# Two column groups of the last output product by seven half products, their operand sums on GpSimd

**Trace summary.** How to read it: one execution, slowest core, us unless ns; L and a number is a source line. 1 busy time by engine, 2 the same in 40 slices (tenths; PEclk the granted TensorE clock), 3 DMA queues, 4 the chain that set the end, 5 groups by cost and what they waited for, 6 DMA issues and landing times.

```text
span 2263.4 us, 26615 instructions
## 1 busy us (share of the span) xinstructions
PE 2250.8 (99%) x10619; PEld 1869.3 (83%) x10619; DVE 1675.2 (74%) x2026; ACT 1333.3 (59%) x1775; POOL 104.6 (5%) x138
## 2 busy tenths in 40 slices
PE   9999999999999999999999999999999999999998
PEld 7778888888888888888888888888888888888887
DVE  6676864887788788787878788788788775457664
ACT  6455444766666666666666666666666564444453
POOL 0000000000000000000000000000000010000000
PEclk9999999999999999999999999999999999999999
DMA  9454455899998998996578999889989645654343
GB/s 358 167 177 163 162 186 186 287 291 273 286 310 258 276 293 267 283 281 236 222 283 237 288 292 259 282 282 266 281 282 262 233 163 206 246 187 149 149 164 116
DMA packets 77148, 542.68 MB, mean 240 GB/s; under 512 B 8682, under 2 KB 9013, under 8 KB 13984
## 3 DMA queue, kind: packets, MB, share of 16 engines
q1 hardware_dynamic: 61568, 429.58, 50.4%
q0 software_dynamic: 15312, 111.28, 22.8%
q10 hardware_dynamic: 144, 0.12, 0.0%
HBM read 534.65 MB, written 6.29 MB: 239 GB/s over the span
## 4 chain that ended last, share of the span: by engine, by line
PE 97%; DVE 2%; ACT 0%; issue 0%; DMA 0%; ACTq 0%; POOLq 0%; POOL 0%; SPq 0%
PE P L360 94%; PE P L363 3%; DVE low L640 0%; DVE R_h L628 0%; DVE R_f L625 0%; DVE R_f_r L625 0%; DMA raw<-in_w_z 0%; DVE R_g L628 0%; DVE X L628 0%; ACT R_h L516 0%; ACT EV L547 0%; DVE st L628 0%; ACT R_g L564 0%; DVE R_f L722 0%; ACT X L516 0%
## 5 line engine op out<-in xcount | busy, mean ns | idle before, releaser
L640 DVE TENSOR_TENSOR low<-raw,hi 128x1024 fp32r<-128x1024 f32 (+3 forms) x694 | 813.0, 1200 | 291.6 <-ACT hi L521 286.9
L521 ACT ACTIVATE hi<-raw 128x1024 fp32r<-128x1024 f32 (+3 forms) x694 | 704.1, 1040 | 471.0 <-PE P L360 308.5
L360 PE MATMUL P<-hi,R_h 128*128 128x512 f32 (+2 forms) x2944 | 939.8, 391 | 1.7 <-DVE low L640 1.1
L360 PE MATMUL P<-hi,R_f_r 128*128 128x512 f32 x2480 | 791.5, 391 | 0.1
L360 PEld LDWEIGHTS P<-hi,R_h 128*128 128x128 f32 x2944 | 552.2, 188 | 117.8 <-issue 7.0
L360 PE MATMUL P<-low,R_h 128*128 128x512 f32 (+2 forms) x1472 | 570.0, 387 | 0.0
L360 PEld LDWEIGHTS P<-hi,R_f_r 128*128 128x128 f32 x2480 | 465.6, 188 | 96.4 <-DVE R_f_r L625 0.3
L360 PE MATMUL P<-low,R_f_r 128*128 128x512 f32 x1240 | 482.5, 389 | 0.0
L640 DVE TENSOR_TENSOR low<-R_f,hi 128x1024 fp32r<-128x1024 f32 x226 | 267.7, 1220 | 83.1 <-ACT hi L521 82.5
L360 PEld LDWEIGHTS P<-low,R_h 128*128 128x128 f32 x1472 | 276.7, 188 | 55.0 <-issue 2.4
L360 PEld LDWEIGHTS P<-low,R_f_r 128*128 128x128 f32 x1240 | 233.0, 188 | 47.0
(11 more groups left out here) (224 smaller groups left out, 1388.0 us busy)
## 6 DMA issues: line engine op xcount, KB each, us to landing
raw<-in_w_d SPq DMA_DIRECT2D x128, 1024.0 KB, 7.1
R_f<-in_w_u POOLq DMA_DIRECT2D x84, 1024.0 KB, 10.9
raw<-in_w_u SPq DMA_DIRECT2D x72, 1024.0 KB, 5.5
raw<-in_w_z SPq DMA_DIRECT2D x45, 1024.0 KB, 4.9
raw<-in_w_i SPq DMA_DIRECT2D x36, 1024.0 KB, 4.9
R_f<-in_w_u SPq DMA_DIRECT2D x28, 1024.0 KB, 7.0
X<-in_w_u SPq DMA_DIRECT2D x28, 1024.0 KB, 8.5
raw<-in_w_mo SPq DMA_DIRECT2D x16, 1024.0 KB, 4.8
```

What stands on the lines that cost most here:

```text
L360: return self.e.matmul(o, l, r, start=start, stop=stop, skip_group_check=True)
L521: self.e.activation(hi, raw, ACT.Copy).then_inc(*self.inc("high_made", ("high", k, d)))
L640: self.e.tensor_tensor(low, raw, hi.bitcast(f32), ALU.subtract).then_inc(*self.inc("low_made", *lows))
```

**Timings so far.**

| | us |
|---|---|
| median of 3 runs | 2265.93 (2265.4 to 2265.96) |
| span of the profiled execution | 2263.4 |
| TensorE busy | 2250.8 (99%) |
| VectorE busy | 1675.2 (74%) |
| ScalarE busy | 1333.3 (59%) |
| GpSimd busy | 104.6 (5%) |

**Reference program.**

```python
o = jnp.concatenate([o_mla, o_nsa, o_mem], axis=-1) @ w_out   # 256 x 2048 by 2048 x 2048
x = x + o
return x * rsqrt(mean(x * x, axis=-1) + EPS) * final_norm_g
```

**Change tried.** Column groups 0 and 1 of the last product are made together by seven half products, with plain tiles of groups 2 and 3 between them. With rows cut in two halves (top, bottom), the contraction in two halves of 8 blocks and the columns in groups 0 and 1, the products 1, 2 and 4 take blocks of the left operand as they are; products 5, 3, 6 and 7 take operand sums 1, 4, 2 and 3. The order on TensorE is: tile 0 of group 2, product 1, tile 1, product 2, tile 2, product 5, tile 3, product 3, tile 0 of group 3, product 6, tile 1, product 7, product 4, and then tiles 2 and 3 of group 3 in the order for the end. Each half product reads two weight tiles, half a tile's matmuls each.

The weights of products 1, 5, 6 and 4 are one chained pair of tiles, loaded after the head group `w_i7` and added to three times; product 7's is another pair, loaded by GpSimd (`third_load`) and added to once (`third_add`). The operand sums are made on GpSimd by the new `operand_sum_apart`, 3, 2, 2 and 3 additions for each of two halves of 128 x 512, and split by `plain_parts` as before. The memory of both is what the attention no longer uses. The steps are put in `later`, behind the two remaining pieces of the columns. Outputs of the products are copied out of PSUM or added to x as the scheme asks; each finished 128 x 512 piece of x gets its squares and its gain at once (`output_of`), in `group_out` too.

The core of the diff (`half_product` was moved out of the MLP and takes the weight name and a function for the operand):

```diff
+Z_BEFORE = {1: ((), ()), 2: ((1,), ()), 4: ((2,), (1,)), 3: ((4,), (2,))}
+CHAINED = "w_u0", "w_u1", "w_o2"
...
+    def operand_sum_apart(self, o, a, rest, ready, done):
+
+        self.wait_ge(ready)
+        for n, (q, op) in enumerate(rest):
+            if n:
+                self.wait_ge(self.own)
+            self.e.tensor_tensor(o, o if n else a, q, op).then_inc(*self.inc("pow_done", *([done] if n == len(rest) - 1 else [])))
...
     def link(mlp_, e, s, j, free):
-        w = a[f"w_u{mlp_}"]
+        w = a[CHAINED[mlp_]]
         if s < 3:
-            E.chain_add(j, m.chain[j], w[8 * e + CHAIN[s + 1] + j], free, ("chained", mlp_, e, s + 1, j))
+            E.chain_add(j, m.chains[mlp_][j], w[8 * e + CHAIN[s + 1] + j], free, ("chained", mlp_, e, s + 1, j))
+        elif mlp_ == 2:
+            return
...
     z_group("w_i7", 0, True)
+    for j in range(2):
+        E.chain_load(j, m.chains[2][j], a["w_o2"][j], [o_m[8 + h, t] for h in range(4) for t in range(2)], ("chained", 2, 0, 0, j))
...
+    def z_sum(n):
...
+        before = [z_made[p] for p in Z_BEFORE[n][0]] + [s_m["parts", p] for p in Z_BEFORE[n][1]] + [list(z_free)]
+        for half, q in enumerate(h4):
...
+            E.operand_sum_apart(z[n][:, q], first, rest, [list(o_cols[k] for k in range(16)), before], s_m[n][half])
...
+    def z_parts(n, *free):
+        s_m["parts", n] = plain_parts(m.ZH[n], m.ZL[n], m.Z_sum[n], [z_made[n], [o_m[12 + h, t] for h in range(4) for t in range(2)], list(free)])
+
+    def output_of(t, g):
+        xs = m.piece(t, g)
+        sums[g, t] = square_sum(xs, m.SUMA[:, t, g:g + 1], xo_m[t, g])
+        if g < 3:
+            ym[t, g] = mark("y")
+            E.times_row(xs, xs, m.R_g[:, 512 * g:512 * g + 512], [sums[g, t], gf_m], ym[t, g])
...
+    def second(b, done):
+        bank_free[b] = [onto_x(0, 0, P[b][:, :], done)]
+        output_of(0, 0)
...
+    def plain_tile(g, q, banks):
+        j, wh, wl = take("w_o2", 4 * g + q)
...
+        done = ("product", j, 1)
+        release(j, done, between=(lambda: group_out(g, banks, [done] * 2)) if q == 3 else None)
+        step()
+
+    def group_out(g, banks, done):
         for t in range(2):
...
+            bank_free[banks[t]] = [onto_x(t, g, P[banks[t]][:, :], done[t])]
+            output_of(t, g)
+
+    def half(n, b, tiles, end, onto=None):
+        if n in (1, 2, 4):
+            k0, rows = (0 if n == 1 else 8), (BOTTOM if n == 4 else TOP)
+            x, ready = lambda k: (oh[k0 + k][:, rows], ol[k0 + k][:, rows]), lambda k: o_cols[k0 + k]
+        else:
+            z = {5: 1, 3: 4, 6: 2, 7: 3}[n]
+            while ("parts", z) not in s_m:
+                step()
+            x, ready = lambda k: (m.ZH[z][:, k, :], m.ZL[z][:, k, :]), lambda k: s_m["parts", z]
+        half_product("w_o2", way[b], x, ready, tiles, end, onto)
...
+    later += [third_load, lambda: z_sum(1), lambda: z_parts(1), lambda: (z_sum(2), third_add()), lambda: z_parts(2),
+              lambda: z_sum(4), lambda: z_parts(4)]
+    straight = pair()
+    way = pair()
+    plain_tile(2, 0, straight)
+    half(1, 0, linked(0), first)
+    plain_tile(2, 1, straight)
+    half(2, 0, plain_of(2), second, ms[1])
+    plain_tile(2, 2, straight)
+    half(5, 1, linked(1), fifth)
+    later.extend([lambda: z_sum(3), lambda: z_parts(3, z_used[1])])
+    plain_tile(2, 3, straight)
+    half(3, 1, plain_of(6), third, ms[5])
+    plain_tile(3, 0, straight)
+    half(6, 0, linked(2), sixth)
+    plain_tile(3, 1, straight)
+    half(7, 0, linked(4), seventh)
+    half(4, 1, linked(3), fourth)
...
+    _, done = gemm("w_o2", oh, ol, o_cols, 16, 512, steps=1, tail=True, begun=(straight, 2, 12))
```

More of the change, by code:

```diff
@@ L1104, in split_part @@
         if kind == "chain":
-            raw, ready = m.chain[more[3] + 2 * (more[2] == 4)], ("chained", *more)
+            raw, ready = m.chains[more[0]][more[3] + 2 * (more[2] == 4)], ("chained", *more)
         elif k == FIRST:
@@ L1262, in flush_all, with gemm @@
             step()
-    def gemm(name, xh, xl, x_names, nk, c, k0=0, steps=1, hold=False, lead=False, tail=False, late=False, behind=4):
-        banks = pair()
+    def gemm(name, xh, xl, x_names, nk, c, k0=0, steps=1, hold=False, lead=False, tail=False, late=False, behind=4, begun=None):
+        banks = begun[0] if begun else pair()
         n = nk // 4
-        groups = [[q] for q in range(n)]
+        groups = [[q] for q in range(begun[1] if begun else 0, n)]
         if lead:
@@ L1289, in gemm @@
                 at_["pause"] = at_["pause"] or late and q == n - 1
[L1290 removed]
+                j, wh, wl = take(name, begun[2] + q if begun else None)
                 blocks.append((q, j, v3(wh, 4), v3(wl, 4)))
@@ L1315, in gemm, with half_product @@
         return banks, done if tail else done[1]
+    def half_product(name, b, x, ready, tiles, end, onto, aside=nop):
+        for n, tile in enumerate(tiles):
+            j, wh, wl = take(name, *tile)
+            if n == 0:
+                aside()
+            wh, wl = v3(wh, 4), v3(wl, 4)
+            for k in range(4):
+                kk = 4 * n + k
+                while ready(kk) is None:
+                    step()
+                h, l = x(kk)
+                whose = ([("product", j, 1)] if k == 3 else []) + ([("used", j, k // 2)] if k % 2 else [])
+                E.product(P[b][:, :], h, l, wh[:, k, :], wl[:, k, :], j, k, onto is None and n == k == 0, n == 1 and k == 3,
+                          [ready(kk), onto], bank_free[b], *whose)
+            done = "product", j, 1
+            release(j, done, between=(lambda: end(b, done)) if n == 1 else None)
+            step()
+        return done
     def plain_parts(h, l, p, ready):
@@ L1931, in parts_of @@
             s_m[n] = plain_parts(SH[n], SL[n], SUM[n], [s_m[n], list(free)])
[L1933 to L1948, removed]
         def down_tile(e, i, banks, middle):
@@ new lines, in onto_x, with from_x, copied @@
+    def onto_x(t, g, src, ready):
+        done = mark("x")
+        E.accumulate(m.piece(t, g), src, [ready, xo_m[t, g]], done)
+        xo_m[t, g] = done
+        return done
+    def from_x(t, g, src, ready):
+        done = mark("x")
+        E.combine(m.piece(t, g), m.piece(t, g), src, ALU.subtract, [ready, xo_m[t, g]], None, done)
+        xo_m[t, g] = done
+        return done
+    def copied(n, b, done):
+        k, name = ev(hold=True), mark("product copied")
+        E.copy_out(EV[k][:, :], P[b][:, :], done, ev_free[k], name)
+        ks[n], ms[n] = k, name
@@ new lines, in sixth, with seventh, fourth @@
+    def sixth(b, done):
+        added(b, done)
+        ms[1] = [ms[1], from_x(0, 1, EV[ks[1]][:, :], ms[1])]
+        output_of(0, 1)
+    def seventh(b, done):
+        added(b, done)
+        ms[1] = [ms[1], from_x(1, 1, EV[ks[1]][:, :], ms[1])]
+        output_of(1, 1)
+    def fourth(b, done):
+        bank_free[b] = [onto_x(1, 0, P[b][:, :], done)]
+        let_go(ks[1], onto_x(1, 0, EV[ks[1]][:, :], ms[1]))
+        output_of(1, 0)
+    def plain_tile(g, q, banks):
+        j, wh, wl = take("w_o2", 4 * g + q)
+        wh, wl = v3(wh, 4), v3(wl, 4)
+        for k in range(4):
+            kk = 4 * q + k
+            while o_cols[kk] is None:
+                step()
+            for t in range(2):
+                whose = ([("product", j, t)] if k == 3 else []) + ([("used", j, k // 2)] if t == 1 and k % 2 else [])
+                E.product(P[banks[t]][:, :], oh[kk][:, 128 * t:128 * t + 128], ol[kk][:, 128 * t:128 * t + 128], wh[:, k, :], wl[:, k, :],
+                          j, k, q == k == 0, q == 3 and k == 3, o_cols[kk], bank_free[banks[t]], *whose)
+        done = ("product", j, 1)
+        release(j, done, between=(lambda: group_out(g, banks, [done] * 2)) if q == 3 else None)
+        step()
@@ new lines, in conduct @@
+    linked = lambda s: [(CHAIN[s] + j if s < 4 else 4 + j, "chain", (2, 0, s, j)) for j in range(2)]
+    plain_of = lambda i: [(i + j,) for j in range(2)]
+    later += [third_load, lambda: z_sum(1), lambda: z_parts(1), lambda: (z_sum(2), third_add()), lambda: z_parts(2),
[6 more added lines that the diff above has]
+    half(2, 0, plain_of(2), second, ms[1])
@@ new lines, in conduct @@
+    plain_tile(2, 2, straight)
[8 more added lines that the diff above has]
+    half(4, 1, linked(3), fourth)
+    for t in range(2):
+        part_m[t] = mark("part")
+        E.norm_part(m.R4[:, t:t + 1], m.SUMA[:, t, 0:3], D, [sums[g, t] for g in range(3)], part_m[t])
```

88 lines of the change are left out of this document (59 added, 29 removed).

**Effect.** The kernel now needs 1.0% more time.

The changed kernel takes 2288.52 us (median of 4 runs, 2288.19 to 2289.86) against 2265.66 us before (4 runs): the ratio is 1.0102, with a 95% interval of 1.0088 to 1.0116. It is slower by 22.9 us.

A forecast was written before the change was run, and what follows sets the result against it. TensorE, busy 99% of the span, was taken as the bound. -5.4 + 5.6 + 7.0 + 1.2 + 1.3 + 3.6 = +13.3 us on the profiled 2263.4, plus 2.5 unchanged around it, gave 2279.2 us; range 2267 to 2291.

The forecast's parts named there:

- rival A: In the last stage, GpSimd adds and VectorE low splits block each other: +6.5 us, 2285.7 us; chance 0.25.
- One tile fewer: On TensorE, seven half products replace eight weight tiles of two column groups: 5.4 us less.
- Rival C: On TensorE, each half tile takes 5.44 us, more than half a tile: adds 32.6 us, 2298 us; chance 0.03.
- Product 5: TensorE waits 5.6 us before it, as sum 1 queues on GpSimd behind an adding load awaiting a low part.
- Product 3: TensorE waits 7.0 us before it, as sum 4's parts stand behind group 2's output and a split's second half.
- Tile (3,1): Its split queues on ScalarE behind the parts of sum 3, itself behind an adding load: 1.2 us of waiting.
- Tile (3,2): Its second half is late by 1.3 us, with lows and two outputs on VectorE during products 7 and 4.
- The clock: TensorE runs at 1.2 GHz for a stretch after each of two long waits: 1.8 us twice, 3.6 us.
- Transfers: Eight more MB of weights travel by DMA, which is 38% used: costs nothing.
- Rival B: GpSimd does not wait, parts precede group 2's output, no long wait or clock loss: -2.4, 2263.5 us; chance 0.16.

The follow-up runs named there:

- the two pairs of runs: Sums on GpSimd against VectorE: in the change's order 2288.52 and 2280.6 us; in the early order, side loads ahead of sum 1, 2281.12 and 2273.31 us.

**Why the prediction was right, and where its sizes were not.**

The forecast was slower, by two long waits before products 5 and 3, from the places in the queues; that is what happened, 2288.5 inside the range (2267 to 2291) and nearer to rival A's 2285.7 than to the forecast's 2279.2. The forecast's own 2270 to 2283 was missed by 5.5 us: the time lies in the range because that reached up to rival A's upper edge, not by the forecast's sizes. Term by term:

**One tile fewer, -5.4.** Held: with it the sum closes to 0.4 us. Rival C is out.

**Product 5, 5.6, measured 8.0.** GpSimd did wait for the low part of product 5's first tile: start 2190.03, t = 23.9 for a forecast of 23.2. Then sum 1 took 9.6 us for 8.1 (+1.5), and the parts' low split 2.04 us for 1.22, beside sum 2 (+0.8). The step that failed here is the price of an add, 1.29, taken from two adds beside PSUM readers.

**Product 3, 7.0, measured 12.0.** The chain of group 2's output is exactly as long as worked out: from 2221.52 to 2228.44, 6.9 us. It began 5.1 us late. "VectorE has 38 us free: nothing, as long as nobody blocks those queues" is the step that failed here: GpSimd blocked it. That GpSimd would be in time held, but with less room: sum 4 ended at 2218.8, t = 52.6 for a forecast of 45.7; its parts' copy on ScalarE came at 2225.89.

**Tile (3,1), 1.2, measured 2.9.** The mechanism held; sum 3 took 10.0 us for 8.1. **Tile (3,2), 1.3, measured 0**: no such wait appeared.

**The clock, 3.6, measured 6.7 in the rows.** There were three slow stretches for two, of 3.5 to 6.2 us; the start of the program was a poor measure of their length. What they cost is less than the rows say: filling the first wait took its stretch away and gained nothing.

**Transfers, "nothing".** Wrong. I read a mean share of 0.38 and added megabytes without their price, and DMA is full for 40 us. In the changed kernel one copy on ScalarE waited 2.9 us for a load and TensorE for none; with the sums on VectorE, leaving out two adding loads gained 3.2 us.

**Rival A** is shown, by the adds put into the kernel before and by the fills, and its price of 6.5 us is 7.4 and 7.8 by the two pairs of runs. Its argument against, that VectorE is idle during most of sum 1, missed that sums 2 and 4 run beside seven splits. In one place its path was another: it had product 3 wait for a late sum 4 (2.7 us more), while product 3 waited 5.0 us more for VectorE's late queue. **Rival B** is out as worked out: with sum 1 begun some 2 us after its columns were there and sum 4's parts ahead of group 2's output, GpSimd still gave 2281.1 us. Even with the sums on VectorE it is not reached. Neither it nor the forecast counted VectorE's whole work: 51.1 + 12 lows of 1.22 + 4 parts of 1.22 + 20 adds of 0.69 is 84.4, more than TensorE's 83.8. (This leaves out five more output instructions, 3.4 us, and that back-to-back records overlap by some 0.08 us each; the runs show 84.6 to 84.9.) On GpSimd the adds cost VectorE as much, through blocked splits.

Open: whether an order exists that comes down to the 84 or 85 us of VectorE, and what the slow stretches behind product 3 cost by themselves.

**What to carry to other kernels.**

Before trading matmuls for sums and splits, add up the work of every engine over the whole stage against the shortened time of the bound one; free time of the old stage is not enough. An addition of two SBUF operands moved from VectorE to GpSimd takes its time from VectorE all the same while VectorE is at work on two SBUF operands; the Trainium skill (Perfetto Trace Analysis, Optimizing Scalar/DVE Operations) says that such a move might not help, and here it cost 7.4 us. A wait that falls in one place is a gain only if the last instruction moves, so look at the end of the stage, not at the wait.

**What I had not expected of the hardware.**

An add on GpSimd and a low split on VectorE took 2.2 to 2.4 us each while both were at work, in the changed kernel and in the kernel before alike, and GpSimd's fills beside the same splits changed none of them (1.215 to 1.228 us). A fill of 128x512 on GpSimd took 0.54 us (20 in 10.81), an add 1.26 to 1.29 where nothing held it up. A start of an adding load on GpSimd that waits for a transfer holds all additions queued behind it, 4.70 and 3.72 us in one run.
